# A hybrid mLSTM, SSD and mixture-of-experts step: an eighth weight slot, places tables in rings of two, the final norm ahead of the round branch

### Which function is being tuned?

```python
def rmsnorm(x, g):
    xf = x.astype(jnp.float32)
    y = xf * lax.rsqrt(jnp.mean(xf * xf, -1, keepdims=True) + EPS)
    return (y * g.astype(jnp.float32)).astype(x.dtype)

def mixer_block(hn, conv_a_prev, conv_b_prev, m_state, s_state, segments, p):
    f32 = jnp.float32
    Bn, L, _ = hn.shape
    u = hn @ p['w_in']
    xa, za, ia, fa, zb, xbc, dtr = jnp.split(u, offs, axis=-1)
    ...
    # causal convolutions; mLSTM head group -> h_a; Mamba-2 (SSD) head group -> y; both in f32
    out = jnp.concatenate([h_a, y], axis=-1).astype(hn.dtype) @ p['w_out']
    ...

def hier_moe(x, p):
    xf = x.astype(jnp.float32)
    p1 = jax.nn.softmax(xf @ p['w_r1'].astype(jnp.float32) + p['b_r1'], axis=-1)
    gp, gidx = lax.top_k(p1, 1)
    l2 = jnp.einsum('bsd,dge->bsge', xf, p['w_r2'].astype(jnp.float32)) + p['b_r2']
    l2 = jnp.take_along_axis(l2, gidx[..., None], axis=2)[:, :, 0]
    v2, i2 = lax.top_k(l2, TOP_K)
    w2 = jax.nn.softmax(v2, axis=-1)
    eid = gidx * N_EPG + i2
    gate = gp * jnp.sum(w2[..., None] * jax.nn.one_hot(eid, N_EXPERTS, dtype=jnp.float32), axis=-2)
    gate = gate.astype(x.dtype)

    def per_row(args):
        xr, gr = args
        hg = jnp.einsum('sd,edf->sef', xr, p['w_gate'])
        hu = jnp.einsum('sd,edf->sef', xr, p['w_up'])
        return jnp.einsum('sef,efd->sd', jax.nn.silu(hg) * hu * gr[..., None], p['w_down'])

    return lax.map(per_row, (x, gate))

def trunk(h, init_states, segments, drop_meta, layers, norm_final):
    outs = []
    for l in range(DEPTH):
        p = layers[l]
        conv_a, conv_b, mst, sst = init_states[l]
        mix, new = mixer_block(rmsnorm(h, p['norm_mix']), conv_a, conv_b, mst, sst, segments, p)
        h = h + mix
        if drop_meta and l == DEPTH - 1:
            h = h[:, N_META:]
        h = h + hier_moe(rmsnorm(h, p['norm_ffn']), p)
        outs.append(new)
    y = rmsnorm(h, norm_final)
    return y, [jnp.stack(s) for s in zip(*outs)]
```

### What does the change do?

- There are eight weight slots in place of seven. The arena grows from 15304 to 17544 columns and takes in the tile `shared` and VS; the eighth slot lies over scratch of the mixer. Half matrix 7 is fetched with half matrices 5 and 6, when the output projection ends.
- PX holds two groups of experts (512 columns) in place of four, and PT two tables in place of eight. VectorE writes a group's places when the group two before it has been used.
- The normed rows of the 8 sample tokens (xn, tile 2) are made by ScalarE, not by GpSimd.
- TensorE's fillers around the ranks are four ahead of the wait for the router and two behind the rank products, where there were two ahead alone.
- The second turn of the first gather stands in the middle of the first half matrix, not behind it.
- The final norm and the output stores stand inside the round, ahead of the branch; SyncE reads the count of rounds after the stores.

```diff
@@ -57,11 +57,11 @@
 UNIT_SLOT = [0, 1, 2, 0, 1, 0, 1, 2, 0, 1, 2, 0, 1, 2]
-PLACES = [3, 4, 5, 0, 1, 2, 6]
+PLACES = [3, 4, 5, 0, 1, 2, 6, 7]
 NX = EG * EPG
...
 GW = EPG * CAP
-XCOLS = NX * CAP
+XCOLS = 2 * GW
@@ -280,7 +280,7 @@

-        arena = sb("arena", [P, 15304])
+        arena = sb("arena", [P, 17544])
         CA = carve(arena, 0, KD, CW)
@@ -306,13 +306,15 @@
         PX = carve(arena, 5888, 3, XCOLS)
-        PT = carve(arena, 8960, NX // 2, NOUT)
-        SEVENTH = 15304 - SLOT
-        shared = sb("shared", [P, 1216])
-        NF = carve(shared, 0, D)
-        ARG = carve(shared, 0, 2, BLKW)
-        SQT = carve(shared, 2 * BLKW, NP)
+        PT = carve(arena, 7424, 2, NOUT)
+        NF = carve(arena, 8048, D)
+        SEVENTH = 17544 - 2 * SLOT
+        assert SEVENTH >= 8048 + D
+        ARG = carve(arena, 15304, 2, BLKW)
+        SQT = carve(arena, 15304 + 2 * BLKW, NP)
+        VS = arena[0:NB, 16520:16520 + D]
+        assert 2 * BLKW + NP <= 1216
@@ -644,21 +645,19 @@

-                if n >= 7:
-                    taken(n - 7, r)
-                sp.dma_start(slot[PLACES[n % 7]], w[x, n % 2]).then_inc(arrived[PLACES[n % 7]], 16)
+                if n >= 8:
+                    taken(n - 8, r)
+                sp.dma_start(slot[PLACES[n % 8]], w[x, n % 2]).then_inc(arrived[PLACES[n % 8]], 16)

...

-                for n in range(7):
-                    if r is not None:
-                        taken(6 * NX - 7 + (n + 2) % 7, r - 1)
-                    w = (gate_v, gate_v, up_v, up_v, gate_v, gate_v, down_v)[n]
+                for n in range(8):
+                    taken(6 * NX - 8 + n, r - 1)
+                    w = (gate_v, gate_v, up_v, up_v, gate_v, gate_v, down_v, down_v)[n]
                     sp.dma_start(slot[PLACES[n]], w[1 if n in (4, 5) else 0, n % 2]).then_inc(arrived[PLACES[n]], 16)
...

-                half_matrix(down_v, 0, down_no(0) + 1, r)
                 for u in range(2):
@@ -695,19 +694,28 @@
             first_unit(down_v, 0, 6, s.mo_ps, KD)
+            first_unit(down_v, 0, 7, s.mo_ps, KD)
+            def token_out(i):
+                t0, m = TOK[i]
+                dst = y_p[0, t0:t0 + m, :] if i < 2 else y_s[:, 0, :]
+                sp.dma_start(dst, YN[0:m, i, :]).then_inc(s.params_in, 16)
             expert_stream(0)
+            for i in range(3):
+                sp.wait_ge(s.y_ready, i + 1)
+                sp.wait_ge(s.h_act, KD + 6 + i + 1)
+                token_out(i)
             again = rounds_of(sp)
...
                     expert_stream(r)
-            for i, (t0, m) in enumerate(TOK):
-                sp.wait_ge(s.y_ready, i + 1)
-                sp.wait_ge(s.h_act, KD + 6 + i + 1)
-                dst = y_p[0, t0:t0 + m, :] if i < 2 else y_s[:, 0, :]
-                sp.dma_start(dst, YN[0:m, i, :]).then_inc(s.params_in, 16)
+                sp.wait_ge(s.params_in, 16 * 11)
+                sp.wait_ge(s.h_act, again * 3 + (KD + 6))
+                for i in range(3):
+                    token_out(i)
+                sp.wait_ge(s.params_in, 16 * 14)
@@ -810,12 +818,6 @@
             g.memset(PX[:, 2, :], 0.0).then_inc(s.padded, 1)
-            pool.wait_ge(s.h_rstd, 1)
-            pool.wait_ge(s.h_act, KD + 6)
-            pool.wait_ge(s.padded, 1)
-            g.tensor_tensor(out=xn[0:NB, 2, :].rearrange("p (u k q) -> p u k q", k=4, q=P),
-                            in0=h_tok[0:NB, 2, :].rearrange("p (u q k) -> p u k q", q=P, k=4),
-                            in1=st3[0:NB, 6:7].unsqueeze(2).unsqueeze(3).to_broadcast([NB, 2, 4, P]), op=ALU.mult).then_inc(s.xn2_ready, 1)
             pool.dma_start(NF, norm_final.rearrange("(o n) -> o n", o=1).to_broadcast([P, D]))\
@@ -1096,7 +1098,9 @@
             act.wait_ge(s.h_rstd, 1)
             act.wait_ge(s.h_act, KD + 6)
-            for i, (_t0, m) in enumerate(TOK[0:2]):
+            for i, (_t0, m) in enumerate(TOK):
+                if i == 2:
+                    act.wait_ge(s.padded, 1)
                 a.activation(by_row4(xn[0:m, i, :]), rows4(h_tok[0:m, i, :]), ACT.Copy, scale=st3[0:m, 4 + i:5 + i])\
                     .then_inc(s.xn2_ready, 1)
@@ -1141,7 +1148,7 @@
                             act.wait_ge(s.pt_ps, r * 8 + (2 * q + j + 1))
-                            a.activation(PT[:, 2 * q + j, :], bank[6 + j][:, 0:NOUT], ACT.Copy).then_inc(s.pt_ready, 1)
+                            a.activation(PT[:, j, :], bank[6 + j][:, 0:NOUT], ACT.Copy).then_inc(s.pt_ready, 1)
                     if x_ == 4 and first:
@@ -1166,26 +1173,31 @@

+                def scaled(i):
+                    m = TOK[i][1]
+                    if first:
+                        act.wait_ge(s.h_rstd, r * 6 + (4 + i + 1))
+                    else:
+                        act.wait_ge(s.y_ready, r * 3 + (i + 1))
+                    a.activation(YN[0:m, i, 0:512], YN[0:m, i, 0:512], ACT.Copy, scale=st3[0:m, 4 + i:5 + i]).then_inc(s.h_act, 1)
+                act.wait_ge(s.h_rstd, r * 6 + 4)
+                for i, (_t0, m) in enumerate(TOK):
+                    act.wait_ge(s.h_add, r * 48 + (4 + 45 + i + 1))
+                    squares = (GT[:, 256:768], HT2.rearrange("p k n -> p (k n)"), AH)[i]
+                    a.activation(squares[0:m, :], h_tok[0:m, i, 512:D], ACT.Square, accum_out=st3[0:m, i:i + 1]).then_inc(s.h_std, 1)
+                    act.wait_ge(s.h_std, r * 9 + (4 + 3 + 2 * i + 1))
+                    a.activation(st3[0:m, 4 + i:5 + i], st3[0:m, i:i + 1], ACT.Sqrt, bias=cnt[0:m, i:i + 1], scale=1.0 / D).then_inc(s.h_std, 1)
+                    if i >= 1:
+                        scaled(i - 1)
+                scaled(2)
             one_round(0, True)
...
                     one_round(r, False)
-            def scaled(i):
-                m = TOK[i][1]
-                act.wait_ge(s.h_rstd, 1 + nr * 3 + (i + 1))
-                a.activation(YN[0:m, i, 0:512], YN[0:m, i, 0:512], ACT.Copy, scale=st3[0:m, 4 + i:5 + i]).then_inc(s.h_act, 1)
-            act.wait_ge(s.h_rstd, 1 + nr * 3)
-            for i, (_t0, m) in enumerate(TOK):
-                act.wait_ge(s.h_add, nr * 48 + (2 + i))
-                link(a.activation(xn[0:m, i, 512:D], h_tok[0:m, i, 512:D], ACT.Square, accum_out=st3[0:m, i:i + 1]))
-                a.activation(st3[0:m, 4 + i:5 + i], st3[0:m, i:i + 1], ACT.Sqrt, bias=cnt[0:m, i:i + 1], scale=1.0 / D).then_inc(s.h_std, 1)
-                if i >= 1:
-                    scaled(i - 1)
-            scaled(2)
@@ -1591,17 +1603,17 @@

-            def places(q0, n):
+            def places(q):

                 for i, (_t0, m) in enumerate(TOK):
-                    o = PX[0:m, i, q0 * GW:(q0 + n) * GW].rearrange("p (x c) -> p x c", c=CAP)
-                    last = v.tensor_tensor(o, iota[0:m, 1:CAP + 1].unsqueeze(1).to_broadcast([m, n * EPG, CAP]),
-                                           bc_last(rank[0:m, i, q0 * EPG:(q0 + n) * EPG], CAP), ALU.is_equal)
+                    o = PX[0:m, i, q % 2 * GW:(q % 2 + 1) * GW].rearrange("p (x c) -> p x c", c=CAP)
+                    last = v.tensor_tensor(o, iota[0:m, 1:CAP + 1].unsqueeze(1).to_broadcast([m, EPG, CAP]),
+                                           bc_last(rank[0:m, i, q * EPG:(q + 1) * EPG], CAP), ALU.is_equal)
                 last.then_inc(s.p_ready, 1)
...
             dve.wait_ge(s.rank_ready, 1)
-            places(0, 1)
+            places(0)
@@ -1652,9 +1664,15 @@

+                if not first:
+                    dve.wait_ge(s.params_in, 16 * 11)
+                    dve.wait_ge(s.y_ready, r * 3)
+                    dve.wait_ge(s.h_act, r * 3 + (KD + 6))
                 rows_out(0)
                 gathered(0)
-                places(1, EG - 1)
+                if not first:
+                    dve.wait_ge(s.pg_ready, r * 4)
+                places(1)
                 for x_ in range(NX):
@@ -1672,22 +1690,27 @@
                             dve.wait_ge(s.pt_ps, r * 8 + 2 * q)
-                        else:
-                            dve.wait_ge(s.p_ready, r * 2 + 2)
+                        dve.wait_ge(s.p_ready, r * 4 + (1 + q))
                         for i, (_t0, m) in enumerate(TOK):
                             last = v.tensor_tensor(PGT[0:m, i, :].rearrange("p (x c) -> p x c", c=CAP),
-                                                   PX[0:m, i, q * GW:(q + 1) * GW].rearrange("p (x c) -> p x c", c=CAP),
+                                                   PX[0:m, i, q % 2 * GW:(q % 2 + 1) * GW].rearrange("p (x c) -> p x c", c=CAP),
                                                    bc_last(G16[0:m, i, q, :], CAP), ALU.mult)
...
                         dve.wait_ge(s.rank_ready, r + 2)
-                        places(0, 1)
+                        dve.wait_ge(s.xg_ps, r * NX + 12)
+                        dve.wait_ge(s.pg_ready, r * 4 + 3)
+                        places(0)
                     if x_ < NX - 2:
...
                         rows_out(p)
+                    if x_ in (1, 5):
```

(73 more changed lines are left out.)

### What does the profiler show before the change?

The page is one execution under the profiler, slowest core; times in us unless marked ns, Lnnn a source line. Parts: engine busy times, 40 slices in busy tenths (PEclk is TensorE's granted clock), DMA queues, the critical chain, the costliest instruction groups (busy, mean ns, idle before and its releaser), DMA issues.

```text
span 819.6 us, 9607 instructions
## 1 busy us (share of the span) xinstructions
PE 779.4 (95%) x3777; PEld 404.6 (49%) x3777; DVE 289.1 (35%) x706; ACT 214.8 (26%) x608; POOL 31.8 (4%) x85
## 2 busy tenths in 40 slices
PE   7999999998999999699999999999999999899995
PEld 5876777776677788433333333333333233233232
DVE  4945537669988311431120030021120200301204
ACT  4246657638554100510101100101001011011013
POOL 7000000010000100100000000000000000000000
PEclk9999999999999999889999999999999999999998
DMA  9943656766785666539999999999999999999992
GB/s 252 334 154 95 210 149 208 226 203 181 247 274 169 271 254 258 231 122 425 429 429 428 426 429 427 428 426 429 426 429 428 429 426 429 426 430 425 429 404 97
DMA packets 75211, 264.20 MB, mean 322 GB/s; under 512 B 7270, under 2 KB 46442, under 8 KB 62856
## 3 DMA queue, kind: packets, MB, share of 16 engines
q1 hardware_dynamic: 73264, 259.02, 81.0%
q0 software_dynamic: 1680, 4.43, 1.5%
q10 hardware_dynamic: 216, 0.07, 0.0%
HBM read 251.68 MB, written 11.99 MB: 322 GB/s over the span
## 4 chain that ended last, share of the span: by engine, by line
PE 75%; DMA 14%; DVE 7%; ACT 2%; issue 1%; POOL 1%; SPq 0%; ACTq 0%; DVEq 0%; POOLq 0%
PE bank L2207 21%; PE bank L1794 10%; DMA ring<-in_w_up 9%; PE bank L2274 9%; PE bank L2071 7%; PE bank L2179 6%; PE bank L2229 4%; PE bank L1782 4%; DMA ring<-in_w_down 4%; PE bank L1887 2%; DVE h_tok L1350 2%; PE bank L1741 1%; PE bank L2218 1%; PE bank L1948 1%; DVE xn L1300 1%
## 5 line engine op out<-in xcount | busy, mean ns | idle before, releaser
L2207 PE MATMUL bank<-ring,arena 128*64 128x512 f32 x880 | 198.2, 596 | 9.3 <-DMA ring<-in_w_up 5.9
L2207 PEld LDWEIGHTS bank<-ring,arena 128*64 128x64 f32 x880 | 59.8, 137 | 131.3 <-issue 115.6
L1794 PE MATMUL bank<-arena,ring 128*128 128x280 f32 x448 | 113.2, 407 | 3.6 <-DVE arena L1491 1.5
L1794 PEld LDWEIGHTS bank<-arena,ring 128*128 128x128 f32 x448 | 83.7, 191 | 26.0 <-issue 4.4
L2274 PE MATMUL bank<-ring,arena 128*64 128x512 f32 x416 | 92.1, 592 | 1.2 <-DMA ring<-in_w_down 1.2
L484 DVE COPY arena<-bank 64x512 f32<-64x512 f32 x15 | 10.2, 683 | 203.8 <-PE bank L2274 203.8
L1665 DVE TENSOR_TENSOR arena<-bank,WG 128x512 f32<-128x512 f32 x16 | 16.9, 1058 | 142.1 <-PE bank L2207 142.1
L2274 PEld LDWEIGHTS bank<-ring,arena 128*64 128x64 f32 x416 | 29.9, 137 | 60.4 <-issue 57.9
L2071 PE MATMUL bank<-arena,ring 128*128 128x264 f32 x256 | 58.7, 388 | 0.0
L2071 PEld LDWEIGHTS bank<-arena,ring 128*128 128x128 f32 x256 | 48.1, 190 | 9.4 <-issue 1.5
L1149 ACT ACTIVATE arena<-bank 128x512 f32<-128x512 f32 x15 | 9.0, 597 | 155.6 <-PE bank L2218 155.6
(11 more groups left out here) (374 smaller groups left out, 788.0 us busy)
## 6 DMA issues: line engine op xcount, KB each, us to landing
ring<-in_w_gate SPq DMA_DIRECT2D x28, 2048.0 KB, 21.6
ring<-in_w_up SPq DMA_DIRECT2D x27, 2048.0 KB, 23.6
ring<-in_w_down SPq DMA_DIRECT2D x26, 2048.0 KB, 24.0
ring<-in_w_in SPq DMA_DIRECT2D x9, 2048.0 KB, 11.1
arena<-in_w_up SPq DMA_DIRECT2D x5, 2048.0 KB, 27.4
out<-h_tok SPq DMA_DIRECT2D x16, 512.0 KB, 5.2
ring<-in_w_out SPq DMA_DIRECT2D x4, 2048.0 KB, 11.0
arena<-in_w_down SPq DMA_DIRECT2D x4, 2048.0 KB, 19.6
```

The costliest lines, as they stand in the source:

```text
L1794: last = mm(b[:, 0:T], slot_k(UNIT_SLOT[u], 512)[:, k, o:o + P], hT[:, k, :], start=(k == 0), stop=(k == KD - 1))
L2207: last = mm(b[CAP * half:CAP * (half + 1), :], XG[x_ // 2 % 2][:, k, (e % 2) * CAP:(e % 2 + 1) * CAP], w[:, kk, half * 512:(half + 1) * 51 ...
```

### What were the times without the change?

| | |
|---|---|
| time, median of 3 | 822.77 us |
| the profiled execution: time, span | 821.44 us, 819.6 us |
| granted TensorE clock, mean of the span | 0.987 |
| TensorE busy | 779.4 us, 95% |
| VectorE, ScalarE, GpSimd busy | 289.1, 214.8, 31.8 us |
| hardware DMA queue 1 | 259.02 MB, 81.0% of 16 engines |
| expert weights: w_gate, w_up, w_down, time to landing (median) | 21.6, 23.6, 24.0 us |
| weight matmuls L2207 on the ring: busy, idle before, of that waiting for w_up | 198.2, 9.3, 5.9 us |

### What happened to the run time?

Faster: a run takes 1.5% less time than it did.

The changed kernel takes 811.13 us (median of 4 runs, 809.58 to 811.90) against 822.79 us (822.59 to 823.55): 0.9854 of the time, 95% interval 0.9837 to 0.9871, or 11.7 us less. The profiled executions are 821.44 us before and 809.58 us after, with spans of 819.6 and 807.8 us, so the two traces have 11.8 us to explain.

The account below looks back on a forecast made before the run. The prediction took the DMA queues, at 428 GB/s from first expert to last, to bound the kernel. Slot 4.9, earlier release 4.2 and tail 2 summed to 11.1 us less, giving 811.7 us, between 808.5 and 816.5.

Parts of the forecast that it names:

- the main mechanism: Experts' weight stream: DMA queues bound it at 428 GB/s; the end is its unpaused start, plus bytes left, plus the tail.
- The forecast of 4.9 us: Idle stretch before the experts' stream: an eighth slot moves 2.10 MB into it, 4.9 us less.
- the rival: Experts: slow fillers delay the gather about 2 us, TensorE limits, SyncE's branch adds 3; 823.5 us; within 0.2%: chance 0.03.
- Forecast 4.2 us: First half matrix's release: 1.9 us from the router's chain, up to 2.9 from the gather, less 0.6 for the turn.
- The first term: Router's chain: with the sample rows on ScalarE, VectorE's 128x12 operation takes about 0.2 us, not 2.06; 1.9 us less.
- The step that named only the gather as slowed by the clock: First gather: fillers keep the clock from falling, ten matmul records take 4.5 us, not 7.43; up to 2.9 us less.
- Forecast 2 us: Tail: the norm precedes VectorE's 3.02 us stand at the round branch; 2 us counted as gained.
- the forecast's reason: Tail: SyncE's load and branch move behind the outputs and may overlap their landing only partly, so 2 us is counted.

### Why was the prediction right, and where a term was off?

**The outcome.** The kernel went from 822.8 to 811.1 us; the forecast was 811.7, in a range of 808.5 to 816.5. Direction, size and the main mechanism held; the terms were less exact than the sum. In the two traces 5.0 us lie ahead of the first fetch into a freed slot (forecast 4.2), 5.4 between that and the first use of the last weights (4.9) and 1.4 behind it (2). That the sum came out within 0.6 us owes something to luck, for two stretches gave more than forecast and one less. By the medians of the single edits, the sample rows alone brought 2.9 us, the fillers 0.9 and the tail 1.5, and taking the eighth slot back cost 5.2: 10.5 of the 11.7.

**The main cause.** The weights of the experts come through DMA queues that run at 428 GB/s, at a share of 1.01, almost from the first freed slot to the end. The change moves one more half matrix of 2.10 MB into the stretch before, in which the queues had stood for part of the time: 340 to 360 us went from 158 to 316 GB/s. With seven slots again, the rest of the change kept, the kernel took 816.3 us, and from the first fetch into a freed slot to the first use of the last weights it was 436.9 us and not 432.1. With eight slots, but the eighth filled only after that first release, it took 817.1 us and the same 436.9. The forecast of 4.9 us (2.10 MB / 428 GB/s) stands against 4.8 measured. It is the largest single part of the 11.7 us; most of the rest is the earlier release, and the tail 1.4. Both runs also put the rival away, in which TensorE is the limit and swallows the slot: TensorE kept up, and its expert matmuls still wait 4.9 us in all for weights, where they had waited 7.8.

**The earlier release.** Forecast 4.2 us (1.9 from the router's chain, up to 2.9 from the gather, less 0.6 for a part of the gather moved ahead), seen 5.0 in the profiled execution (the first fetch into a freed slot went from 360.73 to 355.75). The first term was that GpSimd's work on the sample rows held up VectorE in the router's chain for 1.9 us. It did: GpSimd's operation ran from 339.90 to 342.26 us, and VectorE's 128x12 operation, begun at 340.23, ended at 342.29. With nothing changed but those rows moved to ScalarE it took 0.17 us, and the kernel took 819.6 us, 2.9 less than the 822.5 of the kernel before beside it. The two reductions before it, which have one tensor input, passed at 0.17 and 0.19 us while GpSimd was at work; the one that stuck has two. The Trainium skill (SBUF — State Buffer, § Who interferes with whom) says that a VectorE instruction with two SBUF inputs contends with a GpSimd instruction that reads SBUF, that the port pair they share is an exclusive lock, and that the order of issue decides which of them blocks; the trace agrees, with the later operation ending 0.03 us behind the earlier.

**What was mis-sized.** The step that named only the gather as slowed by the clock fell short: in the trace before, the small rank products ahead of it ran at half clock too, 344.63 to 346.65 us, and now take 342.59 to 343.83, 0.8 us less. The gather itself gave what was forecast, 7.43 to 4.51 us. TensorE's granted clock was 0.50 between 344 and 352 us before, the lower of its two levels (1.2 of 2.4 GHz), after it had stood 4.5 us for the router; after the change it stood 0.9 us and the clock stayed at 1.00. The Trainium skill (TensorE: Matmul & The Clock Gate, § What's actually happening) has the same two levels, the lower one after idleness; this pair of traces agrees, but a run told under "What was not expected" shows the fall after a stand of only 0.9 us. The fillers (matmuls without a result that is used) were credited with all of this, and that was too simple: added alone to the kernel before, they left a stand of 2.8 us, the clock fell while they ran (3.36 us for what takes 1.98), and the kernel took 821.6 us against 822.5, with a ratio of 0.9970 to 1.0000. With the sample rows alone moved, the gather took 6.12 us. Part of these differences is scatter: with only the tail changed, and so the router and gather as before, TensorE stood 4.5 us again, but the rank products ran at full clock, the gather took 6.81 us, and the first fetch came 1.3 us sooner behind the output projection. So most of the 0.8 us of the rank products may be scatter, and some of the release's 5.0. What no single edit reached, and the changed kernel did in its profiled execution, is a gather at full clock from start to end, 4.51 us; that it takes both, a shorter chain and fillers on each side of the ranks, fits these runs, but the two were not tried together without the rest, and they do not ensure it: with both in place and one fetch delayed, the gather took 5.62 us.

**The stream.** The stretch from the first fetch to the first use of the last weights lost 5.4 us in the two traces, 0.6 more than the slot's 4.8. The first two fetches lay 5.48 us apart before (360.73 and 366.21), longer than the 4.9 us that one takes at 428 GB/s, and 3.4 apart after, since the second turn of the first gather (four small matmuls by the identity) now stands inside the first half matrix and not between it and the second. The queues' rates agree: over the 20 us behind the first fetch they moved 369 to 377 GB/s in the four traces with the turn behind the half matrix, and 391 to 394 in the three with it inside, with seven slots or eight. From 377 to 393 GB/s it is 0.32 MB, or 0.75 us at 428 GB/s. Neither the sample rows nor the fillers nor the tail brought this when changed alone. The turn itself was not tried alone, so that it is the turn is argued and not shown. By these figures it gives back in the stream about what it costs the first release, 0.6 us.

**The tail.** Forecast 2 us, measured 1.4. The forecast took VectorE's stand at the round branch as the 3.02 us of "issue" in the chain; VectorE was busy for the first part of it and stood 2.62 us by its own row. The stores begin 2.6 us earlier, counted from the last weights. With the tail's change alone the kernel took 820.9 us (0.9986 of before, 0.9975 to 0.9997), and its last stretch 20.0 us, as in the changed kernel. From the first store to the end it takes 6.2 us where it took 5.1; the whole of these 1.2 us lies behind the issue of the last store. That SyncE's load of the round count and its branch, which now stand there, cost them was the forecast's reason; it was not tried by itself. The traces leave a rival open: before, four packets of instruction loading fell between 810 and 814.5 us, ahead of the first store, and none behind it; with the branch behind the stores, five fall behind the first store. Whether the load, the branch or this loading sets the end stays open.

### What carries over to other kernels?

When a stream of transfers is saturated to the end, look for the last stretch in which its queues stand, and count the bytes that could be moved into it: here a buffer more was worth its bytes divided by the rate when it was filled there, and nothing when it wasn't. The changed kernel's queues still move nothing between 354 and 356 us and only 115 GB/s between 352 and 354, so a ninth slot would find only some 3.5 us left to fill (an estimate from these windows), less than one half matrix. What frees the first buffer is then on the critical path however small it is, so a router chain of 0.2 us operations deserves a look for one that takes 2 us. Moving work ahead of a branch gains only what doesn't come back behind the last store: here 2.6 us less 1.2.

### What was not expected?

- The clock's fall is not a fixed property of the code. With the changed kernel's eighth fetch issued later and no other edit, the fillers behind the ranks took 2.56 us and ten gather records 5.62 (1.98 and 4.51 in the changed kernel), at a granted clock of 0.50 between 348 and 350 us, though TensorE had stood only 0.90 us before the ranks. With seven slots it had stood 0.89 us, and the clock stayed at 1.00. With only the tail changed in the kernel before, TensorE stood 4.5 us and its rank products still ran at full clock; in the trace of the kernel before itself they ran at half. In the case of the delayed fetch the first release came 1.6 us later behind the output projection. The changed kernel's four runs spread over 2.3 us, at mean clocks of 0.989 to 0.994, and the shortest is the one with 0.994. That the spread comes from this stretch fits, but isn't shown.
- Fillers can move the cost of the lower clock as well as remove it: added alone, the four matmul records behind the ranks took 3.36 us and not 1.98, for a gather that was 2.6 us shorter, and the kernel gained 0.9 us by the medians.
